# Scores of one attention unit and value products of the second last unit in one TensorE operation; keys and values of ranges 2 and 3 made in the up projection

## The edit

The score products of both key blocks of a unit become one operation, with the value products and the sums of ones of the unit `AHEAD` = 2 before it behind them in the same operation (kind "rc": begins with rows, ends with columns). What is left at the end of a mixer is drained by operations of kind "c". The sum of the two blocks of exponentials goes to a slot of its own, the second block's exponentials lie in a new class of 3 slots ("B") behind the norm's output in `U`, and the reciprocals of the denominators take the first block's slot. The operation claims its buffers at once (`place_all`). The scheduler counts 0.095 us (`SWITCH`) where an operation begins in another kind than the last ended. Keys and values of ranges 1 and 2, counted from 0, are normed into `hna` (a part of `U`) instead of `h`, and may start from chunk 2 of the up projection; the norm of an attention mixer may start from chunk 10 instead of 8.

```diff
@@ -26,9 +26,14 @@
 FIRST = (7,6,5,4,3,2,1,0)
 GSUM = ((7,),(7,))
 OUTC = 4
+EARLYK = 2
+KVE = (1,2)
+SWITCH = 0.095
+MERGE = 2
+AHEAD = 2
 S_MERGE = 'dve'
 FINE = 2
-EARLYA = 8
+EARLYA = 10
 S_EARLY = "pool"
 S_N2P = (None,None)
 S_N2A = ('pool','pool')
...
@@ -213,9 +219,25 @@
                     best = cand
             return best
 
+        def place_all(bs, t):
+            out = []
+            for b in sorted(bs, key=lambda b: -b.size):
+                p = place(b, t)
+                if p is None:
+                    break
+                t = max(t, p[0])
+                keep = slots[b.cls][p[3]:p[3] + b.size]
+                out.append((b, p, keep))
+                for k in range(b.size):
+                    slots[b.cls][p[3] + k] = (b, {}, 0.0)
+            for b, p, keep in reversed(out):
+                slots[b.cls][p[3]:p[3] + b.size] = keep
+            return (t, out) if len(out) == len(bs) else None
...
@@ -249,9 +271,8 @@
                 raise RuntimeError("no operation can start")
             s, e, i = best
             op = ops[i]
-            for b in op.bufs:
+            for b, p, _ in place_all([b for b in op.bufs if b.slot is None], s)[1]:
                 if b.slot is None:
-                    p = place(b, s)
                     b.slot = p[3]
                     b.free = p[2]
                     for k in range(b.slot, b.slot + b.size):
@@ -259,6 +280,7 @@
                             if g not in b.pre or b.pre[g][0] < pos:
                                 b.pre[g] = (pos, d)
                         slots[b.cls][k] = (b, {}, 0.0)
...
@@ -270,6 +292,9 @@
                 c += 1.3
                 table = op.func
             if e == "pe":
+                if op.kind[0] != mode:
+                    c += SWITCH
+                mode = op.kind[1]
                 if s - free[e] > 3.4:
                     cold = 3.4
                 if cold > 0:
@@ -499,7 +524,7 @@
     din("w_kvl", [128, 2048])
     yT = nc.dram_tensor("yT", [D, TOWN], F32, kind="ExternalOutput").ap()
-    P = Prog({"ps": 8, "F": 5})
+    P = Prog({"ps": 8, "F": 5, "B": 3})
...
@@ -542,7 +567,7 @@
         pAB = [pfl[:, 0:hn1w], pfl[:, hn1w:2 * hn1w]]
         hna = U[:, 0:NCH * HW].rearrange("p (c t) -> p c t", c=NCH)
         LO = NCH * HW
-        Lb = [U[:, LO + i * 1024:LO + (i + 1) * 1024].bitcast(F32) for i in range(2)]
+        FB = U[:, LO:LO + 3072]
 
...
@@ -576,6 +598,13 @@
 
         def fh(b, lo, hi, p0=0, p1=128, f=same):
             return lambda: f(FTh[p0:p1, b.slot * 2 * FW + lo:b.slot * 2 * FW + hi])
+
+        KFB = iU(LO, LO + 3072)
+
+        def bh(b, lo, hi, p0=0, p1=128, f=same):
+            if b.cls == "F":
+                return fh(b, lo, hi, p0, p1, f)
+            return lambda: f(FB[p0:p1, b.slot * 1024 + lo:b.slot * 1024 + hi])
 
         SQP = [(pAB[i], i_pab(i)) for i in range(2)]
         SQA = [(U[:, LO + i * SQN:LO + (i + 1) * SQN].bitcast(F32), iU(LO + i * SQN, LO + (i + 1) * SQN)) for i in range(2)]
@@ -605,9 +634,9 @@
         def mmf(out, lhsT, rhs, start, stop):
             return lambda e: e.matmul(R(out), lhsT=R(lhsT), rhs=R(rhs), start=start, stop=stop)
 
-        def pe(fns, ncols, reads, writes, fixed=0.0):
-            c = fixed + sum(max(n, 140) / 2400.0 + 0.0025 for n in ncols)
-            return padd("pe", fns, reads, writes, c)
+        def pe(fns, ncols, reads, writes, kind="nn"):
+            c = sum(max(n, 140) / 2400.0 + 0.0026 for n in ncols) + (SWITCH if kind == "rc" else 0.0)
+            return padd("pe", fns, reads, writes, c, kind=kind)
@@ -1011,14 +1040,15 @@
             a, b = KV_RANGES[i]
             n = b - a
             mid = (a // 128 * 128) + 384 if i else 252
-            norm(h, i_h, a, a, mid, b, "kvg", 0, None, S_KV)
+            hk, i_hk = (hna, i_hna) if i in KVE else (h, i_h)
+            norm(hk, i_hk, a, a, mid, b, "kvg", 0, SQA if i in KVE else None, S_KV)
             w, wk = sacquire()
             kvw = w[:, 0:2048].rearrange("p (k c) -> p k c", k=8)
             nA, nB = mid - a, b - mid
             b_ = P.buf("ps", 2)
             for o, nn, col in ((0, nA, 512 - nA), (nA, nB, 512)):
-                o_ = pe([mmf(pv(b_, col, col + nn), kvw[:, k, 0:128], h[:, k, o:o + nn], k == 0, k == 7) for k in range(8)], [nn] * 8,
-                   [wk] + i_h(ALLC, o, o + nn), [b_.iv(col, col + nn)])
...
@@ -1063,58 +1092,76 @@
             def xq(ap):
                 return ap.rearrange("p (x q) -> p x q", x=8)
 
-            pbs = []
+            fns, ncols, rd, wr_ = [], [], list(qr), []
+            scs = []
             for rows, ks, vb, mask in parts:
                 sc = P.buf("ps", 2)
-                pe([mmf(pv(sc, e * 512, e * 512 + n, 0, rows, same if full else hq), KT[64 * e:64 * e + 64, g, ks:ks + rows],
-                        h[64 * e:64 * e + 64, 4 * g:4 * g + 4, c0:c0 + nq], True, True) for e in range(2)],
-                   [max(n, 64)], [(("KT", g), ks, ks + rows)] + qr, [sc.iv()], 0.1)
-                pb = P.buf("F")
+                scs.append(sc)
+                fns += [mmf(pv(sc, e * 512, e * 512 + n, 0, rows, same if full else hq), KT[64 * e:64 * e + 64, g, ks:ks + rows],
+                            h[64 * e:64 * e + 64, 4 * g:4 * g + 4, c0:c0 + nq], True, True) for e in range(2)]
+                ncols.append(n)
+                rd.append((("KT", g), ks, ks + rows))
+                wr_.append(sc.iv())
+            attn_rest((fns, ncols, rd, wr_))
+            pbs = []
+            for (rows, ks, vb, mask), sc in zip(parts, scs):
+                pb = P.buf("F" if vb == parts[0][2] else "B")
                 pbs.append(pb)
-                act(fh(pb, 0, 1024, 0, rows, eh), pv(sc, 0, 1024, 0, rows, eh), AF.Exp, 2 * n, [sc.iv()], [pb.iv()], scale=0.125)
+                act(bh(pb, 0, 1024, 0, rows, eh), pv(sc, 0, 1024, 0, rows, eh), AF.Exp, 2 * n, [sc.iv(), KFB], [pb.iv()], scale=0.125)
                 if full:
-                    v = fh(pb, 0, 1024, 0, rows, xq)
-                    tt("dve", v, v, mask.unsqueeze(1).to_broadcast([rows, 8, nq]), ALU.mult, 2 * n, [pb.iv(), KM], [pb.iv()], rate=0.5, lock=True)
+                    v = bh(pb, 0, 1024, 0, rows, xq)
+                    tt("dve", v, v, mask.unsqueeze(1).to_broadcast([rows, 8, nq]), ALU.mult, 2 * n, [pb.iv(), KM, KFB], [pb.iv()], rate=0.5, lock=True)
                 else:
                     for e in range(2):
-                        v = fh(pb, e * 512, e * 512 + n, 0, rows, hq)
-                        tt("dve", v, v, mask.unsqueeze(1).to_broadcast([rows, 4, nq]), ALU.mult, n, [pb.iv(), KM], [pb.iv()], lock=True)
-            pr = [b.iv() for b in pbs]
+                        v = bh(pb, e * 512, e * 512 + n, 0, rows, hq)
+                        tt("dve", v, v, mask.unsqueeze(1).to_broadcast([rows, 4, nq]), ALU.mult, n, [pb.iv(), KM, KFB], [pb.iv()], lock=True)
+            db = P.buf("ps")
+            ob = P.buf("ps")
 
             def product(bf, st):
-                return [mmf(pv(bf, 0, n, 64 * e, 64 * e + 64), st(p[0], p[2]), fh(pbs[k], e * 512, e * 512 + n, 0, p[0]), k == 0, k == 1)
+                return [mmf(pv(bf, 0, n, 64 * e, 64 * e + 64), st(p[0], p[2]), bh(pbs[k], e * 512, e * 512 + n, 0, p[0]), k == 0, k == 1)
                         for k, p in enumerate(parts) for e in range(2)]
 
-            db = P.buf("ps")
-
-            def denominators():
-                if not full:
-                    pe(product(db, lambda rows, vb: ones1[0:rows, :]), [max(n, 64)] * 2, pr + [KON], [db.iv()], 0.1)
-                    return
-                tt(S_MERGE, fh(pbs[0], 0, 1024), fh(pbs[0], 0, 1024), fh(pbs[1], 0, 1024), ALU.add, 1024 if S_MERGE == "pool" else 512, pr, [pbs[0].iv()], lock=True)
-                pe([mmf(pv(db, 0, n, 64 * e, 64 * e + 64), ones1[:, :], fh(pbs[0], e * 512, e * 512 + n), True, True) for e in range(2)], [n],
-                   [pbs[0].iv(), KON], [db.iv()], 0.05)
-
-            if not full:
-                denominators()
+            fns = product(ob, lambda rows, vb: V[0:rows, vb * 128 + g * 64:vb * 128 + g * 64 + 64])
+            if full and MERGE:
+
+                sm = P.buf("F") if MERGE == 2 else pbs[0]
+                tt("dve", bh(sm, 0, 1024), bh(pbs[0], 0, 1024), bh(pbs[1], 0, 1024), ALU.add, 512, [b.iv() for b in pbs], [sm.iv()], lock=True)
+                fns += [mmf(pv(db, 0, n, 64 * e, 64 * e + 64), ones1[:, :], bh(sm, e * 512, e * 512 + n), True, True) for e in range(2)]
+                ncols = [n] * 3
+                rd = [sm.iv()]
             else:
-                ob = P.buf("ps")
-                pe(product(ob, lambda rows, vb: V[0:rows, vb * 128 + g * 64:vb * 128 + g * 64 + 64]), [max(n, 64)] * 2,
-                   pr + [i_V(p[2]) for p in parts], [ob.iv()], 0.1)
-                denominators()
-            li = lctr[0]
-            lctr[0] = li ^ 1
-            L = Lb[li][:, 0:n]
-            es0 = j * 8 + 4 * g
```

(83 more changed lines are left out.)

## The computation

```python
D_MODEL = 1024; BATCH = 2; SEQ = 8192; DEPTH = 4; N_A = 2      # layers 0, 1 pool; 2, 3 attend
HEAD_DIM = 64; N_HEADS = 16; N_KV = 2; WINDOW = BLK = 128; D_FF = 2816; CONV_W = 3

def conv_ffn(h, w_up, conv_w, conv_b, w_down):
    u = h @ w_up                                            # (B,S,2*D_FF)
    S = u.shape[1]
    up = jnp.pad(u, ((0, 0), (CONV_W - 1, 0), (0, 0)))
    u = sum(conv_w[k] * up[:, k:k + S] for k in range(CONV_W)) + conv_b
    gate, val = jnp.split(u, 2, axis=-1)
    return (jax.nn.silu(gate) * val) @ w_down

def swa_sink_attention(q, k, v, sinks):
    # scores of 128 queries against the 256 keys of their own and the block before
    s = jnp.einsum('bnqkgd,bnskd->bnkgqs', qb, kw).astype(jnp.float32) * (HEAD_DIM ** -0.5)
    ...
    s = jnp.where(mask, s, -jnp.inf)
    m = jnp.maximum(jnp.max(s, axis=-1, keepdims=True), sink)
    p = jnp.exp(s - m)
    denom = jnp.sum(p, axis=-1, keepdims=True) + jnp.exp(sink - m)
    pr = (p / denom).astype(v.dtype)
    o = jnp.einsum('bnkgqs,bnskd->bnqkgd', pr, vw)
    return o.reshape(B, S, N_HEADS * HEAD_DIM)

    for l in range(DEPTH):
        h = rmsnorm(x, norm1_g[l])
        if l < N_A:
            x = x + pool_mixer(h, pool_w[l], pool_scale[l])
        else:
            ...
            q = (h @ w_q[j] + b_q[j]).reshape(B, S, N_HEADS, HEAD_DIM)
            o = swa_sink_attention(q, k_sh, v_sh, sinks[j])
            x = x + (o @ w_o[j] + b_o[j])
        h = rmsnorm(x, norm2_g[l])
        x = x + conv_ffn(h, ffn_up[l], ffn_conv_w[l], ffn_conv_b[l], ffn_down[l])
        if l == N_A - 1:
            kv = rmsnorm(x, kv_norm_g) @ w_kv + b_kv
            k_sh, v_sh = jnp.split(kv.reshape(B, S, 2 * N_KV, HEAD_DIM), 2, axis=2)
    return rmsnorm(x, final_g)
```

## Baseline

| | |
|---|---|
| time, median of 3 | 2411.79 us (2409.9 to 2412.56) |
| profiled execution | 2410.22 us, span of its slowest core 2408.7 us |
| spans of the 8 cores | 2404.8 to 2408.7 us |
| granted TensorE clock, mean of a core | 0.995 to 0.997 |
| busy PE / DVE / ACT / POOL | 97% / 73% / 51% / 37% of the span |

### Its profile

How to read it: one execution, slowest core, us unless ns; L and a number is a source line. 1 busy time by engine, 2 the same in 40 slices (tenths; PEclk the granted TensorE clock), 3 DMA queues, 4 the chain that set the end, 5 groups by cost and what they waited for, 6 DMA issues and landing times.

```text
span 2408.7 us, 45297 instructions; the slowest of 8 cores (2404.8 to 2408.7 us)
## 1 busy us (share of the span) xinstructions
PE 2348.4 (97%) x15592; PEld 1455.1 (60%) x15592; DVE 1763.0 (73%) x2422; ACT 1223.9 (51%) x1509; POOL 894.5 (37%) x829
## 2 busy tenths in 40 slices
PE   6999999999999999999899999999999999999997
PEld 3666666666666665664566566566556656665664
DVE  5787797897887887857685777658666855777674
ACT  4642633633624634646464555636644663664452
POOL 2631632632623632630363145136123503542351
PEclk9999999999999999999999999999999999999999
DMA  8765665565666656663467376366536646676675
GB/s 184 143 121 94 106 112 99 99 113 99 106 111 101 106 102 102 102 110 66 81 112 125 65 119 119 72 118 115 104 70 117 116 83 109 112 141 115 107 127 93
DMA packets 68990, 258.61 MB, mean 107 GB/s; under 512 B 6816, under 2 KB 16288, under 8 KB 65696
## 3 DMA queue, kind: packets, MB, share of 16 engines
q0 software_dynamic: 56880, 237.69, 58.2%
q1 hardware_dynamic: 11888, 18.03, 3.3%
HBM read 484.98 MB, written 8.39 MB: 205 GB/s over the span
## 4 chain that ended last, share of the span: by engine, by line
PE 95%; ACT 2%; issue 1%; DVE 1%; DMA 0%; POOL 0%; ACTq 0%; DVEq 0%; SPq 0%; POOLq 0%
PE ps L606 95%; ACT ft L623 1%; DMA x_sb<-xT 0%; ACT L623 0%; ACT ps L623 0%; DVE ft L627 0%; DVE x_sb L627 0%; DVE U L627 0%; POOL ft L634 0%; ACT U L623 0%; DVE x_sb L634 0%; DVE ft L634 0%; DVE h L627 0%; POOL U L634 0%; POOL G L634 0%
## 5 line engine op out<-in xcount | busy, mean ns | idle before, releaser
L606 PE MATMUL ps<-h,wr 128*128 128x342 bf16 (+6 forms) x8448 | 1284.3, 314 | 18.1 <-ACT ft L623 6.1
L627 DVE SCALAR_TENSOR_TENSOR ft<-ps,vecs_sb,ft 128x732 f32<-128x732 f32 (+5 forms) x1056 | 992.8, 951 | 224.4 <-PE ps L606 123.8
L606 PEld LDWEIGHTS ps<-h,wr 128*128 128x128 bf16 x8448 | 822.8, 98 | 474.3 <-issue 32.9
L623 ACT ACTIVATE ft<-ps,vecs_sb 128x732 f32<-128x732 f32 (+5 forms) x528 | 494.4, 939 | 551.8 <-PE ps L606 541.3
L606 PE MATMUL ps<-G,wr 128*128 128x366 bf16 (+9 forms) x4048 | 643.0, 313 | 1.1 <-DVE x_sb L634 1.0
L634 POOL TENSOR_TENSOR G<-ft 128x732 bf16<-128x732 f32 (+5 forms) x264 | 444.5, 1685 | 477.9 <-DVE ft L627 243.2
L606 PEld LDWEIGHTS ps<-G,wr 128*128 128x128 bf16 x4048 | 380.4, 97 | 239.6 <-issue 37.0
L643 POOL DMA_DIRECT2D wr<-w_up x264 | 151.8, 575 | 379.4 <-PE ps L606 363.6
L623 ACT ACTIVATE ft<-x_sb 128x680 f32<-128x680 f32 (+10 forms) x118 | 106.1, 917 | 338.0 <-DVE x_sb L627 258.6
L634 DVE TENSOR_TENSOR x_sb<-ps,x_sb 128x366 f32<-128x366 f32 (+6 forms) x192 | 100.6, 524 | 171.1 <-PE ps L606 168.4
L623 ACT ACTIVATE ft<-ft 128x732 f32<-128x732 f32 (+5 forms) x264 | 207.3, 786 | 15.6 <-DVE ft L627 12.8
(11 more groups left out here) (62 smaller groups left out, 1051.9 us busy)
## 6 DMA issues: line engine op xcount, KB each, us to landing
wr<-w_up POOLq DMA_DIRECT2D x264, 512.0 KB, 5.4
wr<-w_down POOLq DMA_DIRECT2D x92, 704.0 KB, 7.3
sw<-w_q POOLq DMA_DIRECT2D x12, 1024.0 KB, 10.0
sw<-w_o POOLq DMA_DIRECT2D x12, 1024.0 KB, 9.2
sw<-w_pool POOLq DMA_DIRECT2D x6, 512.0 KB, 8.1
x_sb<-xT SPq DMA_DIRECT2D x4, 752.0 KB, 11.9
x_sb<-xT SPq DMA_DIRECT2D x2, 1464.0 KB, 14.4
x_sb<-xT SPq DMA_DIRECT2D x1, 2928.0 KB, 27.4
```

What stands on the lines that cost most here:

```text
L606: return lambda e: e.matmul(R(out), lhsT=R(lhsT), rhs=R(rhs), start=start, stop=stop)
L623: return padd("act", lambda e: e.activation(out=R(out), in_=R(in_), func=func, **kw), reads, writes, 0.19 + 0.08 * np_ + n * 0.000833, fun ...
L627: return padd("dve", lambda e: e.scalar_tensor_tensor(R(out), R(in0), scalar, R(in1), op0, op1), reads, writes, 0.22 + n * 0.00104, lock=lock)
```

## Measured

Change in run time: -1.3%.

| | before | changed |
|---|---|---|
| first session, undisturbed runs | 2409.9 to 2412.6 us | 2379.6 to 2381.3 us |
| second session, medians of undisturbed runs | 2413.4 us | 2383.0 us |
| ratio to before | | 0.9871 (0.9848 to 0.9893); second session 0.9871 (0.9855 to 0.9888) |
| boundaries between kinds in TensorE's queue | 385 | 210 |

The kernel became 1.3% faster, 31 us, about twice the forecast 14 us and under its range of 2390 to 2406 us. A boundary is a place in the queue where a product of one kind (full array, half the rows, half the columns) follows one of another. (Some runs of every kernel are disturbed, such as two of the first four of the changed kernel, with mean clocks of 0.84 to 0.91 on all cores; all times and rows here are of undisturbed ones.)

The account below looks back on a forecast made before the run. The prediction took TensorE, through the length of its instruction stream, to bound the kernel where the change acts. From 2411.8 us it took 16 us for fewer boundaries and added 2 us for new waits: 2398 us, range 2390 to 2406.

Parts of the forecast that it names:

- TensorE bounds, its queue counts: Where the change acts, TensorE is busy 2348.4 of 2408.7 us; its instruction stream's length counts, not a unit's chain.
- Price of a boundary: In TensorE's queue, leaving one kind of product for another costs 0.10 us, read from starts of score products.
- Number of boundaries: In one ten-unit mixer tile, 56 boundaries become 32, 24 fewer or 2.4 us; six such tiles, some larger.
- the forecast's term of 16 us: Gain from fewer boundaries: about 15 us in six mixer tiles, under 1 us in the four halo units.
- Early keys and values taken as worth nothing: Between up and down projection they only move work off; at most 1 or 2 us gained, as much maybe lost.
- 2 us taken off for new waits: Joined operations take six of eight PSUM banks at once, so 2 us of new waits were allowed.
- The feared loss: TensorE waits 0.3 us a unit, 5 us at each moved stage: 30 us lost against 16, 2426 us; chance slower 0.04.

## Review

### Why the forecast had the direction and only half of the size

**The main cause.** 31 us were gained, 2411.8 to about 2380 us. Some 20 us of it are boundaries: a change of TensorE between full-array products, products on half the rows (scores) and products on half the columns (values, sums of ones) costs 0.11 to 0.12 us, and the queue has 210 of them instead of 385. With the same products reordered inside the joined operations, so that only 104 boundaries between half rows and half columns were added, the kernel took 2395.5 instead of 2383.0 us; its mixer stretches grew by 11.6 us, 0.112 us a boundary. 175 times 0.112 is 19.6 us. In the four mixers without keys and values 115 boundaries fewer, 110 of them to or from the full array, gave 13.7 us with 0.2 us less of waits, 0.117 us each. The other 9 to 10 us came with the early keys and values, in the part of the span that holds the two mixers they belong to: that part fell by 15.9 us, of which its 60 fewer boundaries explain 6.7 us. TensorE's waits in it fell from 15.6 to 9.0 us, and its time at half clock from 10.2 us to 6.8 us, which at half speed loses 1.7 us less: 8.3 of the remaining 9.2 us. (The time at half clock is that of the slowest core; over the eight cores it was 3.4 to 13.4 us before and 0 to 6.8 us after.)

**TensorE bounds, its queue counts: right.** It is 95% of the chain that ended last in both kernels, and with the same products it is busy 2325.2 instead of 2348.4 us.

**Price of a boundary, taken as 0.10 us: right in kind, a tenth too small.** Both ways of reading it were in the starts: a pair of score products was followed after 0.32 us where a further pair costs 0.22 us, and in the reordered operation the same ten products took 1.53 instead of 1.31 us, two boundaries apart. The Trainium skill, "TensorEngine Tiling (Array Packing)", section "Key Properties", says that "Changing tiling mode (not just tile) drains the TensorE". The runs agree: each such change cost 0.11 to 0.12 us.

**Number of boundaries, taken as 24 a mixer tile, 144 and a few for the halo: too small.** One tile of ten units was counted and multiplied by six. It had 56 and went to 32, as forecast. But the tiles of twelve units with halo units went from 73 and 75 to 42 each, and those with ten from 61, 57 and 63 to 32, 32 and 30: 175 in all. Together with the price, the forecast's term of 16 us should have been 20 us.

**Early keys and values taken as worth nothing: this step failed.** The forecast put them into the sum at nothing and held that at most 1 or 2 us could be gained; they came with 9 to 10 us. It read only the waits listed for two releasers, 5.4 us on `h` and 9.4 us on `ft`, and passed over two others at the end of the first mixer, 2.3 us and 3.0 us. It did not ask what the side stage does to the down projection, whose pieces are what TensorE does while a mixer's chain runs on the other engines. Keys and values behind the up projection delay the mixer, the pieces are spent on the way, and nothing is left to cover its end and the norm that follows. The end of the first such mixer before:

```profile
1148.59 0.95 PE L606 MATMUL ps<-G,wr 128*128 128x366 bf16 x5
1151.84 5.36 PE L606 MATMUL ps<-h,sw 128*128 128x384 bf16 x32 [2.30 <-DVE h L634]
...
1162.53 3.87 PE L606 MATMUL ps<-h,wr 128*128 128x344 bf16 x24
1169.43 0.45 PE L606 MATMUL ps<-ft,ones_sb 128*128 128x344 bf16 x2 [3.03 <-POOL ft L634]
1171.85 8.92 PE L606 MATMUL ps<-h,wr 128*128 128x344 bf16 x40 [1.97 <-DVE h L627]
1182.29 2.93 PE L606 MATMUL ps<-h,wr 128*128 128x344 bf16 x19 [1.52 <-ACT ft L623]
```

The last `G,wr` piece runs at 1148.59 us; then TensorE waits four times, 8.8 us in all: once for the attention output, and three times in the up projection that it has already begun, twice for the second norm and once for ScalarE, which reads the first products and writes `ft`. In the changed kernel the same place has 60 and 55 products of the down projection and no wait:

```profile
1142.26 9.48 PE L635 MATMUL ps<-G,wr 128*128 128x366 bf16 x60
1151.59 0.45 PE L635 MATMUL ps<-ft,ones_sb 128*128 128x344 bf16 x2
1151.88 8.70 PE L635 MATMUL ps<-G,wr 128*128 128x366 bf16 x55
1160.42 24.81 PE L635 MATMUL ps<-h,wr 128*128 128x344 bf16 x169
```

At the second such mixer the kernel before still had cover, 44 products, and waited 0.23 us, so without the joining there was little to gain there:

```profile
1381.62 6.57 PE L606 MATMUL ps<-G,wr 128*128 128x342 bf16 x44
...
1392.18 6.28 PE L606 MATMUL ps<-h,wr 128*128 128x342 bf16 x40 [0.23 <-DVE h L627]
```

**2 us taken off for new waits: none came where the joining acts on its own.** In the part of the span with the four mixers that have no keys and values, TensorE waited 4.7 us before and 4.5 us after, although a joined operation claims six of eight PSUM slots. The feared loss was real elsewhere. With the joining alone (keys and values late, the attention norm from chunk 8) the kernel took 2415.8 us, ratio 1.0011: it gained 13.9 us in those four mixers and lost 17.6 us in the part with the other two. There its waits rose from 15.6 to 29.5 us and the time at half clock from 10.2 to 30.7 us. That is 13.9 + 10.2 us lost, less 63 boundaries at 0.112 us, 7.1 us: 17.0 us of the 17.6.

**The two halves need each other.** The early keys and values alone, with attention as before, took 2411.6 us, ratio 0.9992: 6.6 us better in the part with their mixers, 4.0 us worse behind it. Each half alone moved the time by under 0.12%, both by 1.3%. Putting back one range of keys and values alone cost 14 us: the stretch behind its up projection went from 101.1 to 113.6 us and the next up projection from 104.0 to 114.0 us, while its own up projection, from which the work moved out, fell from 113.8 to 104.5 us. So what the early keys and values are worth depends on the joined mixers, which run out of other work sooner. Why they do (results that come two units later, six PSUM slots at once, or the shorter chain of TensorE itself) was not tried apart; nor was the other buffer of the early keys and values apart from their earlier place. Beginning the attention norm at chunk 10 instead of 8 gave at most some 3 us: with 8 the ratio was 0.9885 against 0.9871, with overlapping intervals.

### What to carry to other kernels

Where products on half the rows or columns of the array stand among full ones, count the boundaries in the whole queue and price one by start-to-start times; moving such products together pays even where no engine waits. When side work is mixed into a long stage, ask what is left of that stage behind the last dependent step: work that delays the side stage uses up the cover, and the loss shows at the head of the next stage and as a lower clock. Before calling one half of a change worthless because it is off the path, ask whether the other half puts it there.

### What the runs showed of the hardware

Short waits cost more than their length. With the joined operations but the keys and values late, TensorE's waits of 1.05, 2.30, 0.82 and 4.08 us between 1129 and 1157 us left the granted clock at 0.96 over the stretch of 134.2 us, which is 5 us of full speed, more than half of the waits themselves; it fell behind the third of them and again behind the fourth. TensorE ran at the lower of its two levels, 1.2 GHz, for 30.7 us in the part of the span that holds the two mixers with keys and values, against 10.2 us before and 6.8 us in the changed kernel. The Trainium skill, "TensorE: Matmul & The Clock Gate", section "Part 1: The HAM clock gate", describes a gate with two states, 1.2 and 2.4 GHz, set by how busy the array has been recently; the traces have the same two levels and agree.
